# Layer 1's attention mask added by a matrix product in the scores' bank instead of by the vector engine

## The diff under test

For a window unit TensorE first writes the mask into the scores' banks as a product of a 128 x 128 identity and the 128 x 512 mask, twice, both in fp32r; the score matmuls then accumulate onto it. VectorE's maximum and ScalarE's exponentials read the scores in PSUM. The two additions on VectorE are gone. Scores now wait for the exponentials of the unit before (`e_done`) in all cases. VectorE makes fp32r copies of identity and mask once, after the shared keys are rotated.

```diff
@@ Mem
+        self.ident_r = self.fixed("ident_r", [128, 128], F32R)
-        self.mask = at("mask", [128, 2, 2 * W], P1 + 4096)
+        self.mask, self.mask_r = (at(n, [128, 2, 2 * W], P1 + 4096, dt) for n, dt in (("mask", F32), ("mask_r", F32R)))
@@ TensorE: def scores(l, e)
                 if a == 0:
                     pe.wait_ge(q2_ready, STEPS)
-                elif kind_of[a - 1] == "s":
-                    pe.wait_ge(masked, windows[a])
                 else:
                     pe.wait_ge(e_done, a)
...
                 elif kind == "s":
                     pe.wait_ge(q_ready, x + 2)
+                    pe.wait_ge(mask_ready, 2)
+
+                    for g in range(2):
+                        mm(scores_of[:, 2 * g:2 * g + 2, :], m.ident_r[:, :], m.mask_r[:, :, :], start=True, stop=False)
                     for b in range(2):
                         for g in range(2):
                             e_ = slice(64 * g, 64 * g + 64)
-                            last = mm(scores_of[:, 2 * g + b, :], m.qf[e_, x, W * b:W * b + W], m.kT[e_, W * b:W * b + 2 * W], start=True, stop=True)
+                            last = mm(scores_of[:, 2 * g + b, :], m.qf[e_, x, W * b:W * b + W], m.kT[e_, W * b:W * b + 2 * W], start=False, stop=(b == 1))
@@ ScalarE: def exponential(l, e)
-                    src = P[0:r, b, 0:n] if kind == "s" else scores_of[0:r, 2 * b if kind == "sw" else b, 0:n]
+                    src = scores_of[0:r, 2 * b if kind == "sw" else b, 0:n]
@@ VectorE: def largest(l, e)
                 if kind == "s":
-                    P = m.P[s]
-                    v.wait_ge(table_ld, 32)
-                    v.wait_ge(t_done, a - 2)
-                    w = windows[a + 1]
-                    for g in range(2):
-                        last = tt(P[:, 2 * g:2 * g + 2, :], scores_of[:, 2 * g:2 * g + 2, :], m.mask[:, :, :], ALU.add)
-                    last.then_inc(masked, 1)
-                    v.wait_ge(masked, w)
-                    src = P[:, :, :]
@@ VectorE: after rotate(0, J_KV, ...)
+            nc.vector.tensor_copy(m.ident_r[:, :], m.ident[:, :]).then_inc(mask_ready, 1)
+            nc.vector.tensor_copy(m.mask_r[:, :, :], m.mask[:, :, :]).then_inc(mask_ready, 1)
```

More of the change, by code:

```diff
@@ L294, in build @@
         q_ready, v_tr, v_ev, kw_new = (sem(n) for n in "q_ready v_tr v_ev kw_new".split())
-        s_done, masked, m_ready, e_done, p_ready, t_done, pt_ready, o_done, o_used = (
-            sem(n) for n in "s_done masked m_ready e_done p_ready t_done pt_ready o_done o_used".split())
+        s_done, mask_ready, m_ready, e_done, p_ready, t_done, pt_ready, o_done, o_used = (
+            sem(n) for n in "s_done mask_ready m_ready e_done p_ready t_done pt_ready o_done o_used".split())
         g_ready, th_ready, z_ready, z_hi, z_lo, zs_ready, zs_hi, zs_lo = (sem(n) for n in "g_ready th_ready z_ready z_hi z_lo zs_ready zs_hi zs_lo".split())
@@ L332, in build @@
         a_of = lambda l, e: A1 * l + e
[L333 to L336, removed]
         kind_of = [k for l in range(2) for k, _ in att(l)]
```

## The computation

```python
def sink_attend(q, k, v, mask, sink):
    s = jnp.einsum('...qkgd,...skd->...kgqs', q, k, preferred_element_type=jnp.float32) * (HEAD_DIM ** -0.5)
    s = jnp.where(mask, s, NEG)                        # NEG = -1e30
    sk = sink.astype(jnp.float32).reshape(N_KV, GROUP, 1, 1)
    m = jnp.maximum(jnp.max(s, axis=-1, keepdims=True), sk)
    p = jnp.exp(s - m)
    p = p / (jnp.sum(p, axis=-1, keepdims=True) + jnp.exp(sk - m))
    return jnp.einsum('...kgqs,...skd->...qkgd', p.astype(v.dtype), v)

def band_mask(nb):                                     # WINDOW = 128
    qi = jnp.arange(WINDOW)[:, None] + WINDOW
    ki = jnp.arange(2 * WINDOW)[None, :]
    local = (ki <= qi) & (qi - ki < WINDOW)
    valid = (jnp.arange(nb)[:, None, None] * WINDOW - WINDOW + ki[None]) >= 0
    return local[None] & valid

# layer 1, per token block: 16 window heads (2 K/V heads), then 4 memory heads
y  = sink_attend(rope(u), k_att, v_att, mask, sinks)
om = mem_attend(q_mem, mem_k, mem_v)
z  = concatenate([y * silu(g_main), om * silu(g_mem)])
x  = x + z @ w_out
```

## Where the time went without the edit

| what | value |
|---|---|
| median of 3 runs | 674.69 us (674.21 to 676.45) |
| the profiled execution | 673.95 us |
| its span, slowest of 8 cores | 672.2 us (668.4 to 672.2) |
| PE busy | 604.2 us, 90% |
| DVE, ACT, POOL busy | 444.2, 422.6, 429.7 us |
| granted TensorE clock, mean | 0.955 to 0.958 |
| chain that ended last | PE 44%, DVE 19%, ACT 17%, POOL 9% |

### One profiled run, no edit

The page is one execution under the profiler, slowest core; times in us unless marked ns, Lnnn a source line. Parts: engine busy times, 40 slices in busy tenths (PEclk is TensorE's granted clock), DMA queues, the critical chain, the costliest instruction groups (busy, mean ns, idle before and its releaser), DMA issues.

```text
span 672.2 us, 10084 instructions; the slowest of 8 cores (668.4 to 672.2 us)
## 1 busy us (share of the span) xinstructions
PE 604.2 (90%) x3804; PEld 537.0 (80%) x3804; DVE 444.2 (66%) x686; ACT 422.6 (63%) x708; POOL 429.7 (64%) x328
## 2 busy tenths in 40 slices
PE   8995997997997998595999998999989997998993
PEld 7784885885886887395899888999989996887893
DVE  6655766976987989979767767211760567899113
ACT  5497689689689689792276644334365525676520
POOL 1789238738728738769243579769679744455692
PEclk9896998998999999798899999899989998999998
DMA  8700200200200123122454243343655541223301
GB/s 239 260 1 0 103 1 0 103 2 0 93 5 0 67 104 114 32 93 97 169 176 157 95 159 123 105 155 106 249 174 180 163 151 63 78 79 96 98 29 63
DMA packets 19152, 66.96 MB, mean 100 GB/s; under 512 B 2464, under 2 KB 4384, under 8 KB 18720
## 3 DMA queue, kind: packets, MB, share of 16 engines
q1 hardware_dynamic: 19104, 66.32, 29.6%
HBM read 62.86 MB, written 3.46 MB: 99 GB/s over the span
## 4 chain that ended last, share of the span: by engine, by line
PE 44%; DVE 19%; ACT 17%; POOL 9%; issue 8%; DMA 2%; DVEq 0%; SPq 0%; ACTq 0%; POOLq 0%
PE bank L464 13%; PE bank L547 12%; PE bank L694 12%; ACT thr L804 3%; PE bank L516 2%; DVE tg L1213 2%; POOL w_lo L1447 2%; ACT P L886 2%; DMA x_raw<-in_x 2%; ACT sq L760 2%; DVE kvn_raw L1175 1%; DVE P L1242 1%; ACT bank L811 1%; DVE row_stats L1251 1%; ACT aa L810 1%
## 5 line engine op out<-in xcount | busy, mean ns | idle before, releaser
L1447 POOL TENSOR_TENSOR w_lo<-w_raw,w_hi 128x1024 fp32r<-128x1024 f32 x84 | 213.9, 2559 | 85.5 <-ACT w_hi L788 81.0
L464 PE MATMUL bank<-x_hi,w_hi 128*128 128x420 f32 (+1 forms) x312 | 118.2, 379 | 1.7 <-POOL w_lo L1447 1.7
L464 PE MATMUL bank<-x_hi,w_lo 128*128 128x420 f32 (+1 forms) x312 | 111.4, 357 | 0.0
L464 PE MATMUL bank<-x_lo,w_hi 128*128 128x420 f32 (+1 forms) x312 | 111.4, 357 | 0.0
L788 ACT ACTIVATE w_hi<-w_raw 128x1024 fp32r<-128x1024 f32 x82 | 84.6, 1050 | 32.2 <-DVE w_raw L1059 24.7
L1501 POOL TENSOR_TENSOR a<-aa 128x416 f32<-128x416 f32 (+1 forms) x40 | 40.6, 1015 | 84.9 <-ACT bank L811 84.9
L464 PEld LDWEIGHTS bank<-x_hi,w_hi 128*128 128x128 f32 x312 | 60.5, 194 | 25.5 <-issue 22.7
L1143 DVE SCALAR_TENSOR_TENSOR uc<-bank,prm,uc 128x416 f32<-128x416 f32 (+1 forms) x120 | 77.1, 643 | 2.5
L804 ACT ACTIVATE thr<-bank,dvp 64x416 f32<-64x416 f32 (+1 forms) x80 | 47.9, 599 | 38.0 <-PE bank L516 37.0
L694 PE MATMUL bank<-z_hi,w_hi 128*128 128x388 f32 (+1 forms) x192 | 61.1, 318 | 2.9 <-POOL z_lo L1447 2.8
L464 PEld LDWEIGHTS bank<-x_lo,w_hi 128*128 128x128 f32 x312 | 60.6, 194 | 2.4 <-issue 1.4
(11 more groups left out here) (211 smaller groups left out, 1549.8 us busy)
## 6 DMA issues: line engine op xcount, KB each, us to landing
w_raw<-in_w SPq DMA_DIRECT2D x90, 512.0 KB, 3.3
x_raw<-in_x SPq DMA_DIRECT2D x8, 840.0 KB, 8.2
mn_raw<-in_mem_T SPq DMA_DIRECT2D x2, 1024.0 KB, 5.9
x_raw<-in_x SPq DMA_DIRECT2D x2, 784.0 KB, 7.0
x_res<-in_x_res SPq DMA_DIRECT2D x1, 1552.0 KB, 8.6
ks<-in_cache_k SPq DMA_DIRECT2D x2, 512.0 KB, 6.1
vs<-in_cache_v SPq DMA_DIRECT2D x2, 512.0 KB, 6.9
out_mem_k<-mem_kT SPq DMA_DIRECT2D x2, 512.0 KB, 4.1
```

The source lines that it names most:

```text
L464: last = mm(U[n % 3][:, 0:w], a[i][:, k, :], b, start=(k == 0 and q == 0), stop=(k == KT - 1 and q == 2))
L1447: tt(dst, raw, hi.bitcast(F32), ALU.subtract).then_inc(done, 1)
```

## Expected

VectorE was taken to bound the kernel where the change acts, with TensorE nearly full; 6 us (slot 4) + 2 (slots 5 to 10) - 1 (tail) = 7 us slower, so 681.5 us, between 676.5 and 686.5.

## On the chip

New time over old: 1.0242, so slower.

The kernel became slower: 693.8 us, the median of 4 runs (689.6 to 699.49), against 675.57 (674.21 to 677.88); the ratio is 1.0242 (95% interval 1.0173 to 1.0312). Taken once more beside the experiments it was 688.92 us, the median of 4 runs (688.7 to 689.59), ratio 1.0188 (1.0137 to 1.0239). The profiled execution took 689.60 us and its span was 687.8 us, against 673.95 and 672.2: 15.6 us more.

What follows compares the result with a forecast made beforehand.

Steps and rivals of the forecast that it cites:

- The rival: Lost additions free VectorE early, every slot shrinks by up to 1.3 us, the hold costs only slot 4; 670 us; faster 0.10.
- slot 4: Scores of units 6 and 7 each wait for the previous unit's exponentials; unit 7's come near 581.5, not 575.50: 6 us more.
- slots 5 to 10: Loop of 7.1 and 6.3 us behind window units, 6.1 behind memory units: 39 us against about 37, 2 us more.
- slots 1 to 3: VectorE waits for the exponentials there anyway, and the shorter maximum pays for the later scores: zero.
- the tail: The end of the kernel, behind the slots, may give 1 us back.
- A shorter maximum: In slots 1 to 3, VectorE's shorter maximum was to pay for the later scores, leaving a cost of zero.
- The loop: In slots 5 to 10: item 2.9 us, tanh 0.5 with latency, exponentials 2.2, scores 0.7 or 1.5.
- The cost of the products: On TensorE, two products of 512 columns for each of 8 window units: 0.45 us a unit, 3.6 us in all.
- The additions taken off VectorE: The change takes 16 additions of 683 ns off VectorE, 10.9 us in all.

## Afterwards

### Why the prediction was wrong

(A unit is one pass of the attention, an item a block of 24 matmuls of the gate projection, and slot i is item i with the attention work placed beside it. The tanh of an item starts when its matmuls are done and marks the same point in every trace.)

**Main cause.** The change is slower because the scores' banks are held longer: the next unit's scores wait for the last exponential of a window unit instead of its mask addition. With that wait alone changed in the kernel before, the time rose to 686.69 us, ratio 1.0157, and 13.8 of the 15.9 us that the changed kernel loses between the tanh of item 1 and that of item 11 were there, half clock behind the waits included. With the mask products alone, the banks freed as early as before, it was 676.2 us, ratio 1.0001.

**The direction and the cause were right.** The prediction said that the relief of VectorE would buy nothing, since the exponentials come behind the tanh of the item and now hold the banks. Over three slots VectorE fell from 16.88 busy us of 17.90 to 15.40 of 20.13, and the kernel became slower. The rival, that each slot would shrink by up to 1.3 us, did not occur: the later slots became longer.

**The terms.** The prediction added up 6 us for slot 4, 2 us for slots 5 to 10 and nothing for slots 1 to 3, took off 1 us for the tail behind them, and came to 7. The traces have 9.3, 4.5 and 2.2 us, 0.7 us back in the tail and 0.3 us lost ahead of all these: 15.6.

**The step that failed: the size of slot 4, put at 6 us.** The prediction let the scores of unit 6 follow the exponentials of unit 5 and those of unit 7 follow the exponentials of unit 6, and priced all the work behind these waits at full clock. That made 8.6 us from the start of slot 4's tanh (572.9 us) to the scores of unit 7 (581.5). The wait was sized rightly: with 9 and 11 small matmuls put on TensorE ahead of the two waits, and the clock then at 1.00, that stretch took 8.7 us (574.3 to 582.97), and the whole of slot 4, from its tanh to the next, 5.1 us more than before. What was missing is the half clock behind the waits, which the prediction put at nothing. In the changed kernel TensorE stood 2.4 and 2.9 us, and behind both gaps the granted clock was 0.5, that is 1.2 GHz instead of 2.4. The products then took 1.21 us instead of 0.47, the scores 2.01 instead of 1.06, the memory scores 2.07 instead of 1.13, and the next item 4.62 instead of 2.88. From the tanh of item 4 to that of item 5 it took 17.0 us instead of 7.7, up 9.3, and the added matmuls took 4.2 of that away; with them the whole kernel took 684.12 us. The Trainium skill, TensorE: Matmul & The Clock Gate, section "What's actually happening", says that the gate follows how busy the array has recently been; in slot 4 the kernel with added matmuls agrees, as the waits were the same and only the array's activity differed. The longer wait at units 6 and 7 alone, in the kernel before, made 683.86 us, so this one slot accounts for the larger part of the loss.

**Slots 1 to 3, put at zero: 2.2 us.** It was argued that VectorE waits for the exponentials there anyway. That is so, but TensorE used that time to do the scores of unit 3 and item 2. Now it stood from 552.7 to 554.9 us and then worked at half clock: products 1.22 us, scores 2.01, item 4.36, which is about 3.0 us over their full-clock lengths (0.46, 1.06 and 3.08). Against that, the half clock that the kernel before had at unit 5's scores (1.98 us) and item 4 (3.80 us), behind a gap of 2.3 us, is gone. A shorter maximum did not pay for all of it. How much of the 2.2 us is the clock is not shown: nine added matmuls ahead of unit 3's scores did not keep it up (0.53 and 0.62 from 554 to 558 us).

**Slots 5 to 10, put at 39 us against 37: 40.3 against 35.8, counted from the tanh of item 5 to that of item 11.** So half of the miss is the 37, which the kernel before undercut by 1.2 us, and half is the 39. The loop was given as tanh, exponentials, scores, item. In one slot of three another loop was the longer: scores, then VectorE's maximum, then exponentials. There a minimum over 128 x 4 numbers took 1.97 us where 0.16 was usual. The timeline of the changed kernel has it beside a subtraction on GpSimd:

```profile
597.06 1.97 DVE L1242 TENSOR_TENSOR row_stats<-row_stats,neg_sinks 128x4 f32<-128x4 f32 x1
```

```profile
596.61 2.40 POOL L1439 TENSOR_TENSOR w_lo<-w_raw,w_hi 128x1024 fp32r<-128x1024 f32 x1 [0.21 <-ACT w_hi L787]
```

The small one began after the large one and ended with it, at 599.0 us. The Trainium skill, SBUF — State Buffer, section "Who interferes with whom", says that a VectorE instruction with two SBUF inputs contends with a GpSimd instruction that reads SBUF; these rows agree with it. The kernel before has such a pair too, once in three slots:

```profile
592.38 2.35 POOL L1447 TENSOR_TENSOR w_lo<-w_raw,w_hi 128x1024 fp32r<-128x1024 f32 x1 [0.21 <-ACT w_hi L788]
592.40 2.35 DVE L1253 TENSOR_TENSOR row_stats<-row_stats,neg_sinks 128x4 f32<-128x4 f32 x1
```

So the contention is not what the change added; it is what the sum for the new loop left out. Three slots took 20.1 us, not the 19.5 of the prediction, against 17.9 before. No run took the GpSimd work away, so this share of the pace is read from the trace and not tested.

**The cost of the products was sized rightly**, 0.45 us a window unit at full clock against 0.47 measured. (The additions taken off VectorE were put at 10.9 us, 16 times 683 ns; the profile's row of the kernel before gives 10.3 busy us, as the two of a unit overlap a little. The sum does not use it.) Between the tanh of item 1 and that of item 11 the products alone cost 0.8 us, the longer wait alone 13.8, both together 15.9. That they cost more with the hold fits that they then stand behind the gaps, on the path, 1.2 us long at half clock; the reads from PSUM are the other difference, and the two were not separated.

### What to carry to other kernels

Moving work off the busiest engine helps only if it does not tie up what the next unit needs: here the addition that was removed had also been the copy that freed the scores' banks, and it was worth more as a copy than it cost as an addition. Before such a change, write down which instruction frees the buffer before and after, and follow the fixed order of each engine through the slot where two units meet. And when the sum yields a gap on TensorE, look in the trace for such gaps that are already there, and give the forecast a second price with the work behind the gap at half clock. The chain of the kernel before had one, of 2.34 us, and the window scores behind it took 1.98 us instead of 1.09:

```profile
567.21 1.98 PE bank L601 x8
```

Take that price as a possibility and not as a rule, since one gap of 2.5 us had full clock behind it.

### What the runs showed of the hardware

- Fillers of 128 x 128 in fp32 took 0.22 us each at full clock, where 0.13 had been assumed from the transposes. With 29 of them in all put where TensorE waited anyway, the changed kernel took 684.12 us against 688.9 to 689.6; the intervals of the ratios overlap, and the eight cores' spans (679.2 to 682.3 us against 684.2 to 687.8) do not.
- The length of a gap alone did not tell the clock. With the longer wait at units 6 and 7 alone TensorE stood 2.5 us, from 573.4 to 575.9 us, and went on at full clock; in the changed kernel it stood 2.4 us, from 575.5 to 577.9, and went on at half. What it did ahead of each differs (half clock from 567 to 571 us ahead of the first, full clock from 562 us on ahead of the second). And with the mask products alone the clock was 0.55 and 0.60 from 554 to 558 us with TensorE busy in every microsecond from 550 us on, behind 16 matmuls of one column. Which of these things decides is open.
- Maximum over 128 x 1024 took 1.22 us from PSUM as from SBUF. An exponential over 128 x 256 took 475 ns from PSUM and 498 from SBUF, and reading its sum 209 against 187 ns, so the four of a unit were hardly faster.
